# Gates of the third branch: four in plain float32 among the attention steps, four behind the second branch

## The chip, the cores and the metric

The kernel runs on one core of a Trainium2 chip. The metric is the device time of one execution in microseconds, the median of three runs. Its parts that matter here: TensorE (PE in the profile, with the load of weights as PEld), VectorE (DVE), ScalarE (ACT) and SyncE (SP, which here only issues transfers).

## The reference, cut to what matters

The program is two blocks. The first (a convolution and state-space mixer and a mixture of experts) is not touched. The second has two layers; each computes, from the normed input `h` of 256 tokens by 1024:

```python
z = h @ w_in[l]
(cq, ckv, kpe, gq, gk, gv, glr, gr, su, gates) = split_in(z)
o_a = mla_mixer(...)   # attention with 8 heads
o_b = gla_mixer(...)   # linear attention in chunks of 64
o_c = s5_mixer(su, ...)   # a diagonal state-space scan over time
g = jax.nn.sigmoid(gates + gate_b[l]).reshape(B, L, N_BRANCH, D)
merged = (g[:, :, 0] * (o_a @ w_br_mla[l])
          + g[:, :, 1] * (o_b @ w_br_gla[l])
          + g[:, :, 2] * (o_c @ w_br_s5[l]))
x = x + merged @ w_out[l]
h2 = rms_norm(x, norm2_g[l])
x = x + jnp.square(jax.nn.relu(h2 @ w_ff1[l])) @ w_ff2[l]
```

`gates` has 3 x 1024 columns, which the kernel computes as 24 tiles of 128 columns, gate0 to gate23: eight for each of the three branches.

## The kernel before, in words

Everything is kept with features on the 128 partitions and the 256 tokens along the row. A "unit" (`UNITS`) is one column tile of `h @ w_in`: eight products over the 1024 features into one PSUM bank, which ScalarE or VectorE then empties ("drains"). In plain float32 each product of the program shows in the trace as two matmuls, so a gate is 16 rows of L183.

Units are woven into 30 steps (`weave`). Each step has two phases of the attention (`main`: project, heads, scores, mask, exp, prob, turns of the probabilities, then the linear attention) and one of the state-space scan (`space`: per pair of state tiles u the phases demod, scan, out). `TILES` says how many units a step issues. TensorE runs with `leading=True`: it issues a step's units before the step's other work. ScalarE has `settled=True`: it drains a step's units at the end of that step, behind the step's exp and behind `table(u)`, which makes the sines for the next scan. TensorE's units have a ring of two PSUM banks, pb0 and pb1 (`ring`), so a unit can start only when the unit two before it has been drained. The queues run in order: what stands behind a waiting instruction on its engine waits too.

The steps that matter below, with their TensorE work before: step 14 gate7, outputs(3) (L2133); step 15 gate8, the turn of the second probability block (L178, "turn_p1"); step 16 gate9, then attend(1) (L183 with 64 columns out), scores(2) (L1982), inputs (L2121); step 21 gate14, turn_p3; step 22 gate15, attend(3). From step 23 on the first branch's products go in (`FIRST_BRANCH`). VectorE copies a turned block out of PSUM (L2656, "keep_p") ahead of the next scan, and copies attend's result (L2577).

Behind the steps come the second branch (8 products of 4 feature tiles, plain float32), gate16 to gate23, the third branch, and the output projection and feed-forward part. Gate16 to gate23, the third branch and all that follows are computed in split form: both operands are cut into a high and a low float32r part (ScalarE makes the high part by a copy, VectorE the low one by a subtraction), and a product is three matmuls in float32r. The cuts need room: ring slots 4 and 5 and raw slots take the high parts.

Weights come over SyncE's queue into four ring slots (`Slots`, `layer_sp`); a slot is filled again when its last reader is done, which SyncE waits for in the written order. The feed-forward weights follow as blocks j = 0 to 17 (j < 2 is the output projection); block 1 goes into slot 1, block 2 into slot 0. For each block ScalarE makes the high part (`ff_high`, L2269) and VectorE the low part (`ff_low`, L2276), and only then TensorE starts it.

## Time and profile before

| | |
|---|---|
| median of 3 runs | 2359.14 us (2359.01 to 2359.3) |
| the profiled execution | 2360.49 us, of it the span 2358.7 us |
| PE busy | 1990.1 us, 84% of the span |
| DVE busy | 1108.1 us, 47% |
| ACT busy | 746.7 us, 32% |
| mean granted clock of TensorE | 0.923 |

The profile page gives busy times of one execution over the whole program; the second block's two layers lie behind 1333 us of the span. In the layers, the attention steps of layer 0 run from about 1354 to 1587 us, those of layer 1 some 506 us later. A timeline row is: start in us, duration in us, engine, line, operation, output and inputs, and in brackets how long the engine had been idle before it and what it had waited for. Runs of equal instructions are merged into one row with their count.

### The profile page before, as it was taken

Reading aid. Unit: us, or ns where it says so; the run is one execution under the profiler, and the core shown is the slowest. Engines: PE = TensorE matmul, PEld = TensorE weight load, DVE = VectorE, ACT = ScalarE, POOL = GpSimd, SP = SyncE. Lnnn points to the kernel's source line nnn. Section 1 sums busy time; section 2 is a strip of 40 time slices with the busy share of each in tenths; the row PEclk is TensorE's granted clock in tenths of the full one; section 3 lists DMA queues with packets and bytes.
Section 4 is the critical chain, followed back from the end, with each engine's and each line's share of the span. In section 5 each row is a group of like instructions: output and inputs, shape, how many; then the busy total and the mean of one; then the engine's idle time right before and its main releaser. Section 6 shows DMA issues by size and latency. Waiting matters only on the chain.

```text
span 2358.7 us, 30881 instructions
## 1 busy us (share of the span) xinstructions
PE 1990.1 (84%) x12471; PEld 1467.8 (62%) x12471; DVE 1108.1 (47%) x2192; ACT 746.7 (32%) x1216; POOL 28.9 (1%) x49
## 2 busy tenths in 40 slices
PE   6999999878656666666666899889999999899999
PEld 4987789534323323333233576669988867689887
DVE  3988876411101111111111456767876457776854
ACT  4548863100000000000000124644554225644542
POOL 0000000000000000000000200000000200000000
PEclk9999999889778877778787999999999999899999
DMA  9545756999999999999999833323555425225552
GB/s 347 187 156 191 223 164 234 390 427 427 427 427 426 427 427 426 426 427 428 427 427 426 301 108 108 125 72 144 194 188 190 121 82 197 72 73 194 197 180 90
DMA packets 147057, 619.21 MB, mean 263 GB/s; under 512 B 6800, under 2 KB 25776, under 8 KB 122208
## 3 DMA queue, kind: packets, MB, share of 16 engines
q1 hardware_dynamic: 145504, 615.89, 66.7%
q0 software_dynamic: 1408, 1.29, 0.3%
q8 instruction: 103, 1.69, 0.3%
q14 instruction: 42, 0.34, 0.0%
HBM read 622.40 MB, written 1.05 MB: 264 GB/s over the span
## 4 chain that ended last, share of the span: by engine, by line
PE 66%; DMA 20%; DVE 7%; ACT 5%; issue 1%; SPq 1%; DVEq 0%; ACTq 0%
PE pb L183 22%; DMA ring<-in_w 11%; PE pb L423 9%; DMA ar<-in_w 7%; PE pb L1364 6%; PE pb L1339 5%; PE pb L424 4%; PE pb L1303 2%; DMA ring<-in_w_in 1%; PE pb L636 1%; PE pb L638 1%; PE pb L637 1%; PE pb L519 1%; PE pb L518 1%; PE pb L517 1%
## 5 line engine op out<-in xcount | busy, mean ns | idle before, releaser
L183 PE MATMUL pb<-ar,ring 128*128 128x256 f32 (+1 forms) x2016 | 466.7, 389 | 13.5 <-ACT ar L2358 11.1
L183 PEld LDWEIGHTS pb<-ar,ring 128*128 128x128 f32 (+1 forms) x2016 | 383.4, 193 | 83.5 <-ACT ar L2358 12.9
L423 PE MATMUL pb<-act,parts 128*128 128x512 f32 x944 | 336.4, 398 | 0.1
L1339 PE MATMUL pb<-ring,ar 128*32 128x512 f32 x1264 | 255.5, 649 | 70.1 <-DMA ring<-in_w 44.5
L424 PE MATMUL pb<-act,parts 128*128 128x256 f32 x944 | 264.9, 281 | 0.0
L1339 PE MATMUL pb<-ar 128*32 128x512 f32 x784 | 201.9, 667 | 45.2 <-DMA ar<-in_w 28.6
L2276 DVE TENSOR_TENSOR parts<-ring,parts 128x2048 fp32r<-128x2048 f32 x72 | 161.6, 2287 | 105.2 <-ACT parts L2269 105.2
L1364 PE MATMUL pb<-ring,ar 128*32 128x512 f32 x608 | 142.9, 719 | 79.2 <-DMA ring<-in_w 54.3
L423 PEld LDWEIGHTS pb<-act,parts 128*128 128x128 f32 x944 | 177.4, 188 | 39.8 <-DVE parts L2276 0.4
L1586 DVE TENSOR_TENSOR ar<-ar,pb 128x512 f32<-128x512 f32 x16 | 11.0, 688 | 380.9 <-PE pb L1339 380.9
L424 PEld LDWEIGHTS pb<-act,parts 128*128 128x128 f32 x944 | 178.3, 189 | 3.5
L1421 ACT ACTIVATE ar<-pb 128x512 f32<-128x512 f32 x16 | 9.6, 597 | 534.3 <-PE pb L1364 534.3
L1339 PEld LDWEIGHTS pb<-ring,ar 128*32 128x32 f32 x1264 | 66.2, 118 | 177.6 <-issue 176.0
L183 PE MATMUL pb<-ar 128*128 128x128 f32 x512 | 126.7, 420 | 40.9 <-DVE ar L1560 38.7
L183 PEld LDWEIGHTS pb<-ar 128*128 128x128 f32 x512 | 123.4, 335 | 55.4 <-DVE ar L1560 52.3
L2269 ACT ACTIVATE parts<-ring 128x2048 fp32r<-128x2048 f32 x72 | 133.6, 1904 | 60.8 <-PE pb L424 60.8
L1364 PE MATMUL pb<-ar 128*32 128x512 f32 x416 | 115.1, 722 | 44.0 <-DMA ring<-in_w 25.3
L1596 DVE COPY ar<-pb 128x512 f32<-128x512 f32 x16 | 11.1, 692 | 252.0 <-PE pb L1364 252.0
L1364 PEld LDWEIGHTS pb<-ring,ar 128*32 128x32 f32 x608 | 36.2, 129 | 136.4 <-issue 135.4
L1339 PEld LDWEIGHTS pb<-ar 128*32 128x32 f32 x784 | 49.8, 121 | 101.8 <-issue 101.8
L1415 ACT ACTIVATE ar<-pb 128x512 f32<-128x512 f32 x16 | 9.6, 597 | 321.8 <-PE pb L1339 321.8
L912 DVE SCALAR_TENSOR_TENSOR ar<-ar,par 128x256 f32<-128x256 f32 x240 | 101.9, 478 | 0.0
(473 smaller groups left out, 3443.6 us busy)
## 6 DMA issues: line engine op xcount, KB each, us to landing
ring<-in_w SPq DMA_DIRECT2D x109, 2048.0 KB, 29.1
ar<-in_w SPq DMA_DIRECT2D x72, 2048.0 KB, 30.0
ring<-in_w_in SPq DMA_DIRECT2D x36, 2048.0 KB, 8.8
ring<-in_w_ff SPq DMA_DIRECT2D x32, 2048.0 KB, 7.9
ring<-in_w_ada SPq DMA_DIRECT2D x12, 2048.0 KB, 14.2
ring<-in_w SPq DMA_DIRECT2D x10, 1024.0 KB, 12.6
ring<-in_w_ssm_out SPq DMA_DIRECT2D x4, 2048.0 KB, 8.2
ring<-in_w_out SPq DMA_DIRECT2D x4, 2048.0 KB, 7.8
```

The lines of the kernel that those rows point to most:

```text
L183: ins = e.matmul(out, l, r, start=(i == 0), stop=(i == len(pairs) - 1))
L423: e.matmul(p, wh, both, start=first, stop=False)
L424: return e.matmul(k.pb[b][:, 0:T], wl, xh, start=False, stop=False)
L517: e.matmul(k.pb[b][:, 0:T], wh[:, kt, c], m_.nh[:, kt, :], start=(kt == 0), stop=False)
L518: e.matmul(k.pb[b][:, 0:T], wl[:, kt, c], m_.nh[:, kt, :], start=False, stop=False)
L519: ins = e.matmul(k.pb[b][:, 0:T], wh[:, kt, c], m_.nl[:, kt, :], start=False, stop=(kt == 7))
L912: made[m] = o.done(e.scalar_tensor_tensor(uc[:, m, :], ut[:, m, j:j + T], cw[:, m, j:j + 1], uc[:, m, :], ALU.mult, ALU.add), k.s("taps") ...
L1303: ins = e.matmul(moe_sum(k, m), v.yb[:, 128 * m:128 * m + 128], v.swt, start=(q == 0 and m % 2 == 0), stop=(q >= QUADS - 1 and m % 2 == 1) ...
L1339: ins = e.matmul(k.pb[b][32 * j:32 * j + 32, :], v.xg[:, kt, 32 * j:32 * j + 32], w[j][:, kt, :], start=(kt == 0), stop=(kt == 7))
L1364: ins = e.matmul(k.pb[yb[c]][32 * j:32 * j + 32, :], v.ht[:, kt, 32 * j:32 * j + 32], w[j][:, kt, 512 * c:512 * c + 512], start=(kt == 0), ...
L2269: o.done(o.e.activation(high[:, 4 * i:4 * i + 4, :], raw[:, 4 * i:4 * i + 4, :], ACT.Copy), k.s("ff_high"))
L2276: o.done(o.e.tensor_tensor(low[:, 4 * i:4 * i + 4, :], raw[:, 4 * i:4 * i + 4, :], high[:, 4 * i:4 * i + 4, :].bitcast(F32), ALU.subtract) ...
```

## The change

The gates of the third branch are no longer computed in split form: gate16 to gate23 are plain float32 units like the others. Gate16 to gate19 are issued within the steps; `TILES` now puts two units in steps 14, 15 and 21 and one in step 24. Gate20 to gate23 stay behind the second branch. The cuts of gate weights and of `n` on ScalarE and VectorE go away (12 large ScalarE and 12 large VectorE instructions in both layers together, of which 4 and 4 stay, for the third branch's weights), as do the `gate_high` and `gate_low` copies. In a step from 10 on with two units, ScalarE drains the first of them at the start of the step instead of the end. All 24 gate tiles get a place of their own, so gates no longer wait for the branch products; the merged sum takes the place of gates 0 to 7. The order of the weight loads and their slots change.

```diff
@@ -1693,7 +1693,7 @@
 SPACE = [("make", _u) for _u in range(3)] + [(_p, _u) for _u in range(8) for _p in ("demod", "scan", "out")] + [("last", _u) for _u in range(3)]
 PHASES += [("rest", 0)] * (2 * len(SPACE) - len(PHASES))
 
-TILES = [2, 2, 2, 3, 2, 1, 1, 3, 2, 1] + [1, 1, 0] + [1] * 10 + [0] * 7
+TILES = [2, 2, 2, 3, 2, 1, 1, 3, 2, 1, 1, 1, 0, 1, 2, 2, 1, 1, 1, 1, 1, 2, 1, 0, 1] + [0] * 5
 
 FIRST_BRANCH = [0] * 23 + [1, 1, 1, 1, 2, 2, 0]
 
...
@@ -1703,6 +1703,10 @@
     for step, tiles in enumerate(TILES):
         if leading:
             units.more(tiles)
+        if settled and step > 9 and tiles > 1:
+            units.more(1)
+            units.settle()
+            tiles -= 1
         main(*PHASES[2 * step])
         first_branch(step)
         space(*SPACE[step])
...
@@ -1711,7 +1715,7 @@
         main(*PHASES[2 * step + 1])
         if settled:
             units.settle()
-    units.upto("gate15")
+    units.upto("gate19")
 
 
 def first_branch_of(step):
...
@@ -1729,7 +1733,7 @@
         self.oa, self.ob, self.oc = k.tiles(8, 4), k.tiles(12, 4), k.tiles(16, 4)
         self.cq, self.ckv, self.gq, self.gk, self.gr, self.su = (k.tiles(at, n) for at, n in ((20, 3), (23, 2), (25, 2), (27, 2), (29, 4), (33, 4)))
         self.gv = k.flat(37, 1024).rearrange("p (t n) -> p t n", t=2)
-        self.gate = k.tiles(41, 24)
+        self.gate = [k.tiles(at, 1)[:, 0, :] for at in (*range(41, 57), *range(20, 25), 91, 92, 89)]
         self.kpe = k.misc[:, 192:256].rearrange("p (t n) -> p t n", t=2)
         self.lr = k.tiles(89, 1)[:, 0, :]
 
...
@@ -1763,10 +1767,9 @@
         self.p = {n: f[:, 16 * i:16 * i + 16] for i, n in enumerate(names)}
         self.p["mag"], self.p["ph"] = k.misc[:, 32:48], k.misc[:, 48:64]
 
-        self.mg, self.tmp, self.mgl, self.mgh = k.tiles(20, 8), k.tiles(28, 2), k.act[:, 60:68, :], k.act[:, 68:76, :]
+        self.mg, self.tmp, self.mgl, self.mgh = k.tiles(41, 8), k.tiles(28, 2), k.act[:, 60:68, :], k.act[:, 68:76, :]
         self.nh, self.nl = k.act[:, 8:16, :], k.act[:, 16:24, :]
-        self.gate_high = [k.act[:, 79 - m, :] for m in range(8)]
-        self.gate_low, self.oc_high, self.oc_low = k.act[:, 0:8, :], k.act[:, 33:37, :], k.act[:, 16:20, :]
+        self.oc_high, self.oc_low = k.act[:, 33:37, :], k.act[:, 16:20, :]
         self.high = [k.act[:, 24 + m, :] for m in range(32)]
         self.low = [k.act[:, (56 + m if m < 24 else m - 24), :] for m in range(32)]
         self.both = [both_halves(k, 56 + m if m < 24 else m - 24, 24 + m) for m in range(32)]
...
@@ -1782,7 +1785,7 @@
     return {"kpe0": v.kpe[:, 0, :], "kpe1": v.kpe[:, 1, :], "gv0": v.gv[:, 0, :], "gv1": v.gv[:, 1, :], "lr": v.lr[0:16, :]}[name], None
 
 
-CUTS = [("gate16", 3, 4, [8, 512]), ("gate20", 1, 5, [8, 512]), ("w_br_s5_2", 0, 2, [4, 1024])]
+CUTS = [("w_br_s5_2", 0, 1, [4, 1024])]
 
 
 def as_parts(k, i, shape):
...
@@ -1795,10 +1798,7 @@
     name, raw, high, shape = CUTS[b]
     i, count = k.held[l, name]
     o.e.wait_ge(*k.at(f"layer_slot{i}", count))
-    if b < 2:
-        o.e.wait_ge(*k.at("ob", 2 * l + 2))
-    else:
-        o.e.wait_ge(*k.at("mm_branch", 24 * l + 16))
+    o.e.wait_ge(*k.at("mm_branch", 24 * l + 8))
     s = shape[0] // 2
     for half in range(2):
         o.done(o.e.activation(as_parts(k, high, shape)[:, s * half:s * half + s, :], k.slot(raw, [128] + shape)[:, s * half:s * half + s, :], ACT.Copy), k.s("cut_high"))
...
@@ -1862,9 +1862,9 @@
         last = next((n for n in range(at + 1, NUNIT) if UNITS[n][1]), NUNIT) - 1
         slots.load(e, name, i, [128, 8, c1 - c0], w_tile(a["w_in_2"][l], 0, 8, c0, c1), unit_done(l, last))
 
-    def branch(br, i):
+    def branch(br, i, used):
         name = BRANCHES[br][0]
-        slots.load(e, name, i, [128, 4, 1024], w_tile(a[name][l], 0, 4, 0, 1024), ("mm_branch", 24 * l + 8 * br + 8))
+        slots.load(e, name, i, [128, 4, 1024], w_tile(a[name][l], 0, 4, 0, 1024), used)
 
     columns("cq0", 0)
     columns("ckv1", 1)
...
@@ -1875,17 +1875,17 @@
     columns("gk0", 2)
     columns("gv0", 1)
     columns("lr", 2)
-    columns("gate0", 3)
+    columns("gate0", 1)
+    columns("gate4", 3)
     slots.load(e, "lr_gate", 0, [16, 256], a["gla_w_gate_2"][l], ("mm_gate", l + 1))
-    columns("gate4", 1)
     columns("gate8", 2)
+    columns("gate12", 1)
     slots.load(e, "glu", 0, [128, 4, 512], w_tile(a["s5_w_glu_2"][l], 0, 4, 0, 512), ("mm_glu", 4 * l + 4))
-    columns("gate12", 3)
-    branch(0, 1)
-    branch(1, 2)
     columns("gate16", 3)
-    columns("gate20", 1)
-    branch(2, 0)
+    columns("gate20", 2)
+    branch(0, 1, ("mm_branch", 24 * l + 24))
+    branch(1, 3, ("mm_branch", 24 * l + 16))
+    branch(2, 0, ("mm_branch", 24 * l + 24))
     slots.load(e, "raw", 3, [128, 8, 512], ff_source(a, l, 0), ("ff_low", 2 * (NSPLIT * l + 1)))
     for j in range(1, NSPLIT):
         if j < 3:
...
@@ -1907,7 +1907,7 @@
 
     def unit_parts():
         for i, (name, cols, at, wide, on) in enumerate(UNITS):
-            if cols and i < AT["gate16"]:
+            if cols:
                 w = landed(name, [128, 8, cols[1] - cols[0]])
             b = ring.take(("unit", l, i))
             if i < NLEAD:
...
@@ -1926,16 +1926,6 @@
                 for j in range(8):
                     e.wait_ge(*k.at("n_in", 8 * l + j + 1))
                     ins = e.matmul(k.pb[b][0:wide, 0:T], w[:, j, at:at + wide], n[:, j, :], start=(j == 0), stop=(j == 7))
-            elif i >= AT["gate16"]:
-                cut = (i - AT["gate16"]) // 4
-                wl, wh = (as_parts(k, s, CUTS[cut][3]) for s in CUTS[cut][1:3])
-                c = slice(at, at + 128)
-                for j in range(8):
-                    e.wait_ge(*k.at("cut_low", 6 * l + 2 * cut + j // 4 + 1))
-                    e.wait_ge(*k.at("gate_low", 8 * l + j + 1))
-                    e.matmul(k.pb[b][:, 0:T], wh[:, j, c], v.gate_high[j], start=(j == 0), stop=False)
-                    e.matmul(k.pb[b][:, 0:T], wl[:, j, c], v.gate_high[j], start=False, stop=False)
-                    ins = e.matmul(k.pb[b][:, 0:T], wh[:, j, c], v.gate_low[:, j, :], start=False, stop=(j == 7))
             elif name[:-1] in ("kpe", "gv"):
                 ts = slice(128 * int(name[-1]), 128 * int(name[-1]) + 128)
                 ins = k.group(e, k.pb[b][:, 0:wide], [(n[:, j, ts], w[:, j, at:at + wide]) for j in range(8)])
...
@@ -2264,7 +2254,7 @@
         o.e.wait_ge(*k.at("ff_low", 2 * (NSPLIT * l + 1)))
         o.e.wait_ge(*k.at("mm_branch", 24 * l + 24))
     else:
-        o.e.wait_ge(*k.at("mm_unit", NUNIT * (l + 1)))
+        o.e.wait_ge(*k.at("ob", 2 * l + 2))
     for i in range(2):
         o.done(o.e.activation(high[:, 4 * i:4 * i + 4, :], raw[:, 4 * i:4 * i + 4, :], ACT.Copy), k.s("ff_high"))
 
...
@@ -2353,9 +2343,14 @@
                 acc = k.pb[k.bank["unit", l, i]][:, 0:T]
                 if name.startswith("gate"):
                     m = int(name[4:])
-                    if m >= 16:
-                        e.wait_ge(*k.at("branch", 24 * l + 8))
-                    o.done(e.activation(v.gate[:, m % 16, :], acc, ACT.Sigmoid, bias=k.par(f"gateb{l}")[:, m:m + 1]), k.s("unit_ac"))
+                    if m == 16:
+                        e.wait_ge(*k.at("mm_q", 4 * l + 4))
+                        e.wait_ge(*k.at("mm_kv", 4 * l + 4))
+                    elif m == 21:
+                        e.wait_ge(*k.at("roped", 4 * l + 4))
+                    elif m == 23:
+                        e.wait_ge(*k.at("mm_gate", l + 1))
+                    o.done(e.activation(v.gate[m], acc, ACT.Sigmoid, bias=k.par(f"gateb{l}")[:, m:m + 1]), k.s("unit_ac"))
                 else:
                     to, func = unit_place(v, name)
                     o.done(e.activation(to, acc, func), k.s("unit_ac"))
...
@@ -2454,16 +2449,10 @@
     e.wait_ge(*k.at("s5_phase", l + 1))
     angle(0)
     weave(units, main, space, lambda step: None, settled=True)
-    cut_high(k, o, l, 0)
-    e.wait_ge(*k.at("mm_out", 8 * l + 8))
-    for m in range(8):
-        if m == 7:
-            e.wait_ge(*k.at("oc", l + 1))
-        o.done(e.activation(v.gate_high[m], v.n[:, m, :], ACT.Copy), k.s("gate_high"))
-    cut_high(k, o, l, 1)
+    e.wait_ge(*k.at("oc", l + 1))
     for m in range(4):
         o.done(e.activation(v.oc_high[:, m, :], v.oc[:, m, :], ACT.Copy), k.s("oc_high"))
-    cut_high(k, o, l, 2)
+    cut_high(k, o, l, 0)
     units.upto("gate23")
     ff_high(k, o, l, 0)
     for m in range(8):
...
@@ -2778,7 +2767,7 @@
     o.done(o.after(t2).tensor_tensor(v.ct[0], v.ct[0], wide[0], ALU.subtract), k.s("s5_c"))
     def branch(br, m):
         at = 24 * l + 8 * br + m
-        acc, g = k.pb[k.bank["branch", at]][:, 0:T], v.gate[:, (8 * br + m) % 16, :]
+        acc, g = k.pb[k.bank["branch", at]][:, 0:T], v.gate[8 * br + m]
         e.wait_ge(*k.at("mm_branch", at + 1))
         after_unit(k, e, l, f"gate{8 * br + m}")
         if br == 0:
...
@@ -2798,18 +2787,14 @@
         e.wait_ge(*k.at("mg_high", 8 * l + m + 1))
         o.done(e.tensor_tensor(v.mgl[:, m, :], v.mg[:, m, :], v.mgh[:, m, :].bitcast(F32), ALU.subtract), k.s("mg_low"))
 
-    cut_low(k, o, l, 0)
-    after_unit(k, e, l, "gate15")
-    for m in range(8):
-        e.wait_ge(*k.at("gate_high", 8 * l + m + 1))
-        o.done(e.tensor_tensor(v.gate_low[:, m, :], v.n[:, m, :], v.gate_high[m].bitcast(F32), ALU.subtract), k.s("gate_low"))
-    for m in range(8):
-        branch(1, m)
-    cut_low(k, o, l, 1)
     for m in range(4):
         e.wait_ge(*k.at("oc_high", 4 * l + m + 1))
         o.done(e.tensor_tensor(v.oc_low[:, m, :], v.oc[:, m, :], v.oc_high[:, m, :].bitcast(F32), ALU.subtract), k.s("oc_low"))
-    cut_low(k, o, l, 2)
+    for m in range(5):
+        branch(1, m)
+    cut_low(k, o, l, 0)
+    for m in range(5, 8):
+        branch(1, m)
     units.upto("gate23")
     ff_low(k, o, l, 0)
     for m in range(8):
```

Three places show how the change moves instructions. In all of them pb0 and pb1 are the two PSUM banks of the units.

TensorE in layer 0, step 14 to the inputs of step 16, before. L183 with 128x256 x8 is a gate (gate7, gate8, gate9), L2133 is outputs(3), L178 is turn_p1, L183 with 64x128 is attend(1), L1982 is scores(2), L2121 is inputs:

```order
L183 MATMUL pb1<-ar,ring 128x256 x8
L2133 MATMUL pb4<-ar 32x256 x8
L183 MATMUL pb0<-ar,ring 128x256 x8
L178 MATMUL pb7<-const,ring 128x128 x4
L183 MATMUL pb1<-ar,ring 128x256 x8
L183 MATMUL pb5<-ring,ar 64x128 x4
L1982 MATMUL pb6<-ring 128x256 x2
L1982 MATMUL pb7<-ring 128x256 x2
L2121 MATMUL pb2<-ar 128x256 x4
```

The same stretch of TensorE after the change (outputs(3) is now L2123, scores(2) L1972, inputs L2111):

```order
L183 MATMUL pb1<-ar,ring 128x256 x8
L183 MATMUL pb0<-ar,ring 128x256 x8
L2123 MATMUL pb4<-ar 32x256 x8
L183 MATMUL pb1<-ar,ring 128x256 x8
L183 MATMUL pb0<-ar,ring 128x256 x8
L178 MATMUL pb7<-const,ring 128x128 x4
L183 MATMUL pb1<-ar,ring 128x256 x8
L183 MATMUL pb5<-ring,ar 64x128 x4
L1972 MATMUL pb6<-ring 128x256 x2
L1972 MATMUL pb7<-ring 128x256 x2
L2111 MATMUL pb2<-ar 128x256 x4
```

Gate8 now stands ahead of outputs(3), and gate9 and gate10 both stand ahead of turn_p1; gate11 stands where gate9 was.

ScalarE in layer 0, from the exp of step 14 to the drain of gate10, after the change (before, one drain less stood at the start, and gate8 was drained only behind the angle; L2388 is the exp, L2423 to L2425 the table of sines, L2353 a gate's drain, L2418 the angle):

```order
L2353 ACTIVATE ar<-pb1,par 128x256 [waits s_mm_unit]
L2388 ACT_TABLE_LOAD
L2388 ACTIVATE ring,ar<-ring,ar 128x128 [waits s_yc_low]
L2388 ACTIVATE ring,ar<-ring,ar 128x128 x3
L2423 ACTIVATE ar<-ar 128x512 [waits s_dt]
L2424 ACT_TABLE_LOAD
L2424 ACTIVATE ar<-ar 128x512 [waits s_ac_layers]
L2425 ACTIVATE ar<-ar,misc 128x512
L2353 ACT_TABLE_LOAD
L2353 ACTIVATE ar<-pb0,par 128x256 [waits s_mm_unit]
L2353 ACTIVATE ar<-pb1,par 128x256 [waits s_mm_unit]
```

Gate7 is drained ahead of the exp, gate8 behind the table of sines (where gate7 was before), and gate9 right behind gate8.

TensorE in steps 21 and 22, before (gate14, turn_p3 as two rows of L178, gate15, attend(3)):

```order
L183 MATMUL pb0<-ar,ring 128x256 x8
L178 MATMUL pb7<-const,ring 128x128 x4
L178 MATMUL pb5<-const,ring 128x128 x4
L183 MATMUL pb1<-ar,ring 128x256 x8
L183 MATMUL pb6<-ring,ar 64x128 x8
```

And after (gate16, gate17, turn_p3, gate18, attend(3)):

```order
L183 MATMUL pb0<-ar,ring 128x256 x8
L183 MATMUL pb1<-ar,ring 128x256 x8
L178 MATMUL pb7<-const,ring 128x128 x4
L178 MATMUL pb5<-const,ring 128x128 x4
L183 MATMUL pb0<-ar,ring 128x256 x8
L183 MATMUL pb6<-ring,ar 64x128 x8
```

Gate17 now stands between gate16 and the turn.

SyncE's last loads of a layer, before (L1895 are the feed-forward blocks from j = 1 on; s_mm_unit counts the units, s_ada_columns the branch products, s_cb the glu products, s_low the low parts):

```order
L1842 DMA ring<-in_w_br_gla_2 128x4x1024 [waits s_mm_unit]
L1842 DMA ring<-in_w_in_2 128x8x512 [waits s_mm_unit]
L1842 DMA ring<-in_w_in_2 128x8x512 [waits s_ada_columns]
L1842 DMA ring<-in_w_br_s5_2 128x4x1024 [waits s_cb]
L1842 DMA ring<-in_w_out_2 128x8x512 [waits s_mm_unit]
L1895 DMA ring<-in_w_out_2 128x8x512 [waits s_mm_unit]
L1895 DMA ring<-in_w_ff1_2 128x8x512 [waits s_ada_columns]
```

And after:

```order
L1842 DMA ring<-in_w_in_2 128x8x512 [waits s_mm_unit] x2
L1842 DMA ring<-in_w_br_mla_2 128x4x1024 [waits s_mm_unit]
L1842 DMA ring<-in_w_br_gla_2 128x4x1024 [waits s_mm_unit]
L1842 DMA ring<-in_w_br_s5_2 128x4x1024 [waits s_cb]
L1842 DMA ring<-in_w_out_2 128x8x512 [waits s_ada_columns]
L1895 DMA ring<-in_w_out_2 128x8x512 [waits s_ada_columns]
L1895 DMA ring<-in_w_ff1_2 128x8x512 [waits s_ada_columns]
```

The load of block 1 waited for the last gate before, and waits for the last product of the third branch now, like that of block 2.

## Rows read from the trace of the kernel before

**Rows 1.** Part 1 of the page: busy time of the engines.
```profile
PE 1990.1 (84%) x12471; PEld 1467.8 (62%) x12471; DVE 1108.1 (47%) x2192; ACT 746.7 (32%) x1216; POOL 28.9 (1%) x49
```

**Rows 2.** Windows: stretch, length, busy of PE, PEld, DVE, ACT, POOL; clock; DMA.
```profile
1490.00:1510.00 20.00, 13.40 (x59) 9.42 (x58) 16.18 (x30) 10.65 (x21) 0.00 (x0) 0.83 0.29 105
1604.00:1627.00 23.00, 23.00 (x192) 22.92 (x191) 12.83 (x15) 6.93 (x9) 0.00 (x0) 1.00 0.26 93
...
1504.00:1506.00 2.00, 2.00 (x6) 1.57 (x5) 1.97 (x5) 1.97 (x4) 0.00 (x0) 0.50 0.00 0
```

**Rows 3.** Timeline of TensorE, layer 0, steps 14 to 16 and 21 to 22.
```profile
1486.77 3.72 PE L183 MATMUL pb<-ar,ring 128*128 128x256 f32 x16
1493.60 1.92 PE L2133 MATMUL pb<-ar 128*32 128x256 f32 x16 [3.11 <-DVE ar L2746]
...
1499.40 0.66 PE L178 MATMUL pb<-const,ring 128*128 128x128 f32 x4 [0.23 <-DVE ring L2636]
1503.32 6.58 PE L183 MATMUL pb<-ar,ring 128*128 128x256 f32 x16 [3.26 <-ACT ar L2358]
...
1541.09 1.09 PE L178 MATMUL pb<-const,ring 128*128 128x128 f32 x8 [0.92 <-DVE ring L2636]
1544.48 6.49 PE L183 MATMUL pb<-ar,ring 128*128 128x256 f32 x16 [2.30 <-ACT ar L2358]
```

**Rows 4.** Timeline of TensorE, layer 1, the same two gates.
```profile
2008.75 6.46 PE L183 MATMUL pb<-ar,ring 128*128 128x256 f32 x16 [3.26 <-ACT ar L2358]
...
2049.79 6.42 PE L183 MATMUL pb<-ar,ring 128*128 128x256 f32 x16 [2.29 <-ACT ar L2358]
```

**Rows 5.** Timeline of ScalarE, layer 0: two drains, and the exponentials of step 19.
```profile
1502.79 0.47 ACT L2358 ACTIVATE ar<-pb,par 128x256 f32<-128x256 f32 x1
...
1530.04 1.28 ACT L2403 ACT_TABLE_LOAD   x1 [6.82 <-PE pb L1982]
...
1543.95 0.47 ACT L2358 ACTIVATE ar<-pb,par 128x256 f32<-128x256 f32 x1
```

**Rows 6.** Timeline of VectorE, layer 0: copies out of PSUM.
```profile
1505.17 0.68 DVE L2656 COPY ring<-pb 128x512 f32<-128x512 f32 x1
...
1552.08 0.42 DVE L2577 COPY ar<-pb 128x256 f32<-128x256 f32 x1 [1.99 <-PE pb L183]
...
1564.64 1.28 DVE L2691 COPY ar<-pb 128x512 f32<-128x512 f32 x2
```

**Rows 7.** Timeline of TensorE, layer 0: gate0, and steps 24 and 26.
```profile
1448.08 3.72 PE L183 MATMUL pb<-ar,ring 128*128 128x256 f32 x16 [1.01 <-DMA ring<-in_w_in]
...
1560.87 2.00 PE L2080 MATMUL pb<-ring,ar 64*128 64x64 f32 x32
...
1571.17 1.92 PE L2133 MATMUL pb<-ar 128*32 128x256 f32 x16 [2.02 <-DVE ar L2746]
```

**Rows 8.** Timeline of TensorE: second branch, first split gate, third branch's start.
```profile
1587.18 17.53 PE L183 MATMUL pb<-ar,ring 128*128 128x256 f32 x80 [0.18 <-ACT ar L2452]
1604.37 0.47 PE L1936 MATMUL pb<-act,parts 128*128 128x256 f32 x1
...
1627.59 0.28 PE L2163 MATMUL pb<-act,parts 128*128 128x256 f32 x1
```

**Rows 9.** Timeline of SP, ACT, DVE and PE behind the third branch; page's part 6.
```profile
1639.30 112.27 SPq L1895 DMA_DIRECT2D ring<-in_w_ff  x11
...
1643.38 3.71 ACT L2269 ACTIVATE parts<-ring 128x2048 fp32r<-128x2048 f32 x2
...
1645.38 4.49 DVE L2276 TENSOR_TENSOR parts<-ring,parts 128x2048 fp32r<-128x2048 f32 x2 [1.45 <-ACT parts L2269]
...
1666.44 0.42 DVE L2827 TENSOR_TENSOR act<-ar,act 128x256 fp32r<-128x256 f32 x1
...
1667.07 0.28 PE L425 MATMUL pb<-act,parts 128*128 128x256 f32 x1
...
ring<-in_w_out SPq DMA_DIRECT2D x4, 2048.0 KB, 7.8
```

10 lines of the change are left out of this document (5 added, 5 removed).

## The prediction

> **What bounds the kernel now.** I read the page first: TensorE is busy 84% of the span [rows 1]. That average hides two kinds of stretches, so I took windows next. Where the split gates run, TensorE is busy 23.00 of 23 us at full clock; in steps 14 to 16 it is busy 13.40 of 20 us at a mean clock of 0.83 [rows 2]. So in the first kind every matmul removed is time gained, and in the second an added matmul may be free, if it falls where TensorE waits. Then the timelines of TensorE, ScalarE and VectorE for those steps [rows 3 to 7] tell what it waits for: 3.11 us for VectorE's scan, 3.26 us and 2.30 us for ScalarE's drain of a gate (the PSUM bank of the gate two before), 2.02 us for the last scan. Behind both waits for ScalarE the gate takes 6.4 to 6.6 us instead of 3.7 [rows 3, 4]: the granted clock in it is 0.50, which is the 1.2 GHz of the two levels 1.2 and 2.4 [rows 2]. Last, the timeline behind the third branch [rows 9], where VectorE, ScalarE and the weight loads set the time and not TensorE.
>
> The change touches both layers alike, and layer 1 repeats the waits of layer 0 to 0.1 us [rows 3, 4], so I work out layer 0 and double it.
>
> **Cost of one gate.** The second branch and half of glu are 80 matmuls in 17.53 us [rows 8], 0.219 us each, so a plain gate of 16 is 3.5 us in a dense stretch; alone between other work it is 3.6 (3.72 to the modelled end) [rows 3]. Eight split gates take 1604.37 to 1627.59 = 23.2 us [rows 8], 2.9 each. So a plain gate is 0.6 us dearer than a split one; what is to be gained is place.
>
> **Term 1, behind the second branch: -9.2 us.** 23.2 us of split gates go, 4 x 3.5 = 14.0 us come. The cuts that went along (ScalarE and VectorE) lay beside TensorE's full stretch and are worth nothing. What stays for the third branch (one cut, four small copies) is done while the second branch and gates 20 to 23 run.
>
> **Term 2, gate0: -1.0 us.** Gate0 waited 1.01 us for its weights [rows 7], which stood behind kv's slot. They now take slot 1, which is free when gv1 is done, three steps earlier. TensorE's outputs(1) feed VectorE from there, which idles then, so all of it passes on.
>
> **Term 3, steps 14 to 16: +4.2 us.** Gate8 goes into the 3.11 us wait ahead of outputs(3): 3.6 us there push outputs(3) by some 0.4, for which nobody waits yet, and gate9 takes gate8's place. Gate9's bank is free (gate7 is drained at the start of step 14). But gate10 needs gate8's bank, and ScalarE drains gate8 where it drained gate7 before, behind exp and the table of sines: 1502.79 [rows 5]. So gate10 starts at 1503.3, where gate9 started, after a wait of some 4 us, and I give it gate9's 6.5 us at the low clock. It ends at 1509.8, where attend(1) could start before. Now turn_p1 (0.6) and gate11 (3.6) stand ahead of attend(1): +4.2 us on TensorE. Worse for VectorE: its copy of the turned block ran at 1505.17 without a wait [rows 6] and now has to wait for turn_p1, to 1510.4: +5.2 us, and the scan, the mask and the exp of step 17 stand behind it. Up to scores(3) TensorE is the later one, and ScalarE's exponentials of step 19 had waited 6.82 us for it [rows 5]. So +4.2 goes through ScalarE (eb, exp, table, drain) to the drain at 1543.95, now at about 1548.1.
>
> **Term 4, steps 21 and 22: +4.6 us.** The same again: gate17 needs gate15's bank and starts where gate15 did before, plus term 3: 1544.48 + 4.2 = 1548.7, after a wait of some 4.4 us, again at the low clock. The turn (1.0) was done before gate15 and now comes behind gate17, and gate18 (3.6) stands ahead of attend(3), for which VectorE waits [rows 6]: +4.6.
>
> **Term 5, step 24: +1.7 us.** Gate19 (3.6) goes ahead of a branch product and of the inner products, which end at 1562.8 [rows 7]; VectorE copies these from 1564.64 without a wait [rows 6]. Slack 1.8, so VectorE comes 1.8 later at worst, 1.7 by my count of the hand-overs, and TensorE waited for its scan anyway (2.02 us) [rows 7]: the delay passes on.
>
> **Term 6, the load of block 1: +3.2 us.** Its slot is now the one that holds the high part of the third branch's weights, so the load starts with that of block 2, at the third branch's end: 1639.3 in the old times [rows 9]. It lands 7.8 us later (the median of such loads) [rows 9], at 1647.1. ScalarE cut that block from 1643.38 on; it now starts 3.7 later, and VectorE's low part with it. TensorE itself needs block 1 only some 0.5 us before it is ready. But VectorE then works without a pause on h, n and the squares, up to the last low part of n, which ended at 1666.86, 0.2 before the product that needs it (the pair ahead of L425 at 1667.07, 0.35 us long) [rows 9]. Of 3.7 us VectorE absorbs 0.2 and TensorE 0.3: +3.2. The bounds are 0 (the load hidden) and 3.7.
>
> **Sum.** -9.2 - 1.0 + 4.2 + 4.6 + 1.7 + 3.2 = +3.5 us a layer, +7.0 in both. The profiled execution took 2360.5 us, so it would be 2367.5; it lies 1.4 above the median of the runs, 2359.1, and against that I say 2366.1 us.
>
> **What costs nothing.** The separate gate tiles take away a wait of ScalarE that was over when reached. The first branch's weights are asked for at gate15's end in step 20 and used in step 23, the second's at gate19's end in step 24 and used behind step 29. A step takes about 6.9 us (1503.32 to 1544.48 for six [rows 3]), so the steps give some 20 and 35 us, where a load lands in about 8. Without that cover a late one would cost its lateness in full.
>
> **The clock.** The trace has a wait of 3.11 us with full clock behind it and two, of 3.26 and of 0.92 + 2.30, with the low one [rows 3]. My two waits are longer than any of these, with no other work inside, so I take the low clock for both; the other end is the full clock, 2.9 us less for each of four gates, 11.6 in all. The Trainium skill (TensorE: Matmul & The Clock Gate, section "What's actually happening") says that the throttled state is the default and that activity releases it. By that rule the gate put into the 3.11 us wait speaks for the full clock, and the new gathered wait against it. The trace agrees in that the work behind each 6.5 us gate runs at full clock again.
>
> **Rivals.**
> (a) The waits fill up. If the second gate of a step found its bank empty, gates 16 to 19 would cost only what the idle time does not hold: 3.11 + 3.26 + 0.92 + 2.30 + 2.02 = 11.6 of 14.4 us, so +2.8 instead of 10.5 for terms 3 to 5. Then a layer is at -4.2 and the time 2350.7. For it speaks that the earlier drain is made for this; against it that gate8 and gate15 are still drained behind the sines.
> (b) The clock stays at 2.4 GHz in the four gates: 2366.1 - 11.6 = 2354.5. For it: the first idle is filled. Against: rows of 3.26 and 2.30 us that lost it.
> (c) Block 1's load is hidden: 2366.1 - 6.4 = 2359.7. Against it: ScalarE's cut began at once when it was free.
> (d) TensorE loses its clock once more, in the first group of the hidden layer, where it now waits for one low part of n after another (five pairs of 0.35 us in about 4.8 us). The price is again 2.9 a layer: 2371.9. It decides if that stretch is as empty as the one that lost the clock in step 21, where 1.1 us of work stood between waits of 0.92 and 2.30 us [rows 3]; it is near that, so it can go either way.
> (e) The change does not do what it says, since ScalarE empties a gate sooner that nobody waits for: that is my forecast's own mechanism, and has no time of its own.
>
> **Chances.** My sum 0.55, (a) 0.10, (b) in whole 0.05, (c) or part of (b) 0.14, (d) 0.16. A measurement of this kernel tells about 0.2% from no change, 4.7 us: faster is below 2354.4, slower above 2363.9. Faster: (a) and half of (b), 0.13. Same: the rest of (b), (c), and 0.08 of my own case with some of the clock back, 0.25. Slower: 0.62. The range that should hold the time 8 times in 10 is 2357 to 2373; my own case alone is 2362 to 2369.
>
> **What would show it.** In the new trace of layer 0: gate9 straight behind outputs(3), then some 4 us idle for ScalarE's drain and a gate of 6.5 us ahead of turn_p1; VectorE's copy of the turned block waiting about 5 us; in step 21 a wait of more than 4 us between two gates; no DMA wait at gate0; the second branch starting about 9 to 10 us later; 14 us of plain gates behind it; ScalarE's first cut of block 1 waiting for a DMA, and the first product group of the hidden layer stretched by 3 us. I am wrong in terms 3 and 4 if the second gate starts without a wait or at full clock, and in term 6 if the cut of block 1 starts as early as before.

## The result, and the profile after

The changed kernel takes 2363.8 us (median of 22 runs, 2359.84 to 2368.16); the kernel before, on the same chip, 2359.3 us (22 runs, 2351.29 to 2362.95). The ratio is 1.0018, with a 95% interval of 1.0012 to 1.0024: some 4.5 us slower. I had said 2366.1, with 7.0 us lost against the profiled execution. The profiled execution of the changed kernel has a span of 2361.7 us, 3.0 more than before.

The busy times, first part of the page:

```profile
PE 2001.3 (85%) x12343; PEld 1471.4 (62%) x12343; DVE 1085.6 (46%) x2168; ACT 730.6 (31%) x1194; POOL 28.9 (1%) x49
```

TensorE has 128 matmuls fewer and is busy 11 us longer, VectorE and ScalarE are busy 22 and 16 us less [rows 1]. None of this tells the time. It is found between milestones. I use four: the start of a layer's first q projection (S), the start of the second branch (B), the start of the third branch (T), and the end of the layer (the next S, or the span's end). S, B and T of layer 0 after, with one row of term 2 and one of term 5 (timeline of TensorE; start, duration, engine, line, operation; in brackets the idle time before and what ended it):

```profile
1386.08 5.75 PE L183 MATMUL pb<-ring,ar 128*128 128x384 f32 x16
...
1446.65 3.69 PE L183 MATMUL pb<-ar,ring 128*128 128x256 f32 x16 [0.41 <-ACT ar L2356]
...
1577.44 1.92 PE L2123 MATMUL pb<-ar 128*32 128x256 f32 x16 [0.98 <-DVE ar L2735]
...
1593.45 31.35 PE L183 MATMUL pb<-ar,ring 128*128 128x256 f32 x144 [0.18 <-ACT ar L2447]
1624.45 0.47 PE L2153 MATMUL pb<-act,raw 128*128 128x256 f32 x1
```

The same milestones, layer 0 / layer 1, in us, for every kernel of this study, each from its own profiled execution. Each figure is one start less another (the changed kernel: 1593.45 - 1386.08 = 207.37); in the kernel before S stood at 1386.88 and 1892.20, B and T of layer 0 as in [rows 8].

| kernel | S to B | B to T | T to end | median |
|---|---|---|---|---|
| before | 200.3 / 200.2 | 40.4 / 40.4 | 264.6 / 225.9 | 2359.3 |
| changed | 207.4 / 207.3 | 31.0 / 31.0 | 267.0 / 232.0 | 2363.8 |
| changed, high part in the first branch's slot | 207.4 / 207.3 | 31.0 / 31.0 | 263.5 / 228.5 | 2359.1 |
| changed, second gate behind the turn | 206.0 / 205.9 | 31.0 / 31.0 | 268.4 / 230.3 | 2360.6 |
| changed, no sooner drain | 210.7 / 212.9 | 31.0 / 31.0 | 267.5 / 230.3 | 2370.2 |
| changed, useless work in the waits | 204.1 / 204.1 | 31.0 / 31.0 | 267.2 / 231.9 | 2360.3 |
| changed, drains ahead of exp in 14, 20 | 198.4 / 198.4 | 31.0 / 31.0 | 268.5 / 231.6 | 2346.9 |
| ... with the slot too | 198.3 / 198.2 | 31.0 / 31.0 | 265.3 / 227.3 | 2337.0 |
| ... and the drain of step 17 | 200.6 / 200.8 | 31.0 / 31.0 | 266.7 / 227.6 | 2344.4 |
| ... slot, 14, 20, and gate 20 in step 26 | 204.1 / 202.4 | 28.4 / 28.4 | 265.3 / 226.1 | 2343.4 |
| before, plain gates behind the branch | 200.4 / 200.7 | 44.8 / 44.8 | 263.1 / 226.1 | 2367.9 |
| before, gate 0 in slot 1 | 197.7 / 197.5 | 40.4 / 40.4 | 263.4 / 225.9 | 2354.5 |
| before, drains ahead of exp in 14, 20 | 201.9 / 201.7 | 40.4 / 40.4 | 266.5 / 228.3 | 2364.9 |
| ... with useless work in the waits | 197.9 / 197.7 | 40.4 / 40.4 | 263.4 / 225.8 | 2353.8 |

So before to after: +7.07 and +7.04 up to the second branch, -9.4 twice to the third, +2.4 and +6.1 behind it, and 0.8 less ahead of layer 0. The sum is 14.1 - 18.8 + 8.5 - 0.8 = 3.0, the difference of the spans.

Steps 14 to 16 and 21 to 22 of layer 0 after (timeline of TensorE, [rows 3] answers to it):

```profile
1485.31 7.17 PE L183 MATMUL pb<-ar,ring 128*128 128x256 f32 x32
1492.42 1.92 PE L2123 MATMUL pb<-ar 128*32 128x256 f32 x16
1494.27 3.72 PE L183 MATMUL pb<-ar,ring 128*128 128x256 f32 x16
1501.87 5.22 PE L183 MATMUL pb<-ar,ring 128*128 128x256 f32 x16 [3.88 <-ACT ar L2353]
1506.93 0.60 PE L178 MATMUL pb<-const,ring 128*128 128x128 f32 x4
1507.37 3.62 PE L183 MATMUL pb<-ar,ring 128*128 128x256 f32 x16
1510.92 0.66 PE L183 MATMUL pb<-ring,ar 128*64 128x128 f32 x8
...
1545.76 5.41 PE L183 MATMUL pb<-ar,ring 128*128 128x256 f32 x16 [4.31 <-ACT ar L2353]
...
1555.43 1.15 PE L183 MATMUL pb<-ring,ar 128*64 128x128 f32 x16
```

Gates 7 and 8 run back to back, outputs(3) has no wait any more, gate 9 follows; then TensorE stands 3.88 us for the bank of gate 8. ScalarE had been free to empty it: it drained gate 7, waited 4.47 us for VectorE at the exponentials, and came to gate 8 only behind these and the sines (timeline of ScalarE after; the first row is gate 7, the second the first exponential, the last gates 8 and 9 together):

```profile
1489.07 0.47 ACT L2353 ACTIVATE ar<-pb,par 128x256 f32<-128x256 f32 x1 [2.04 <-PE pb L183]
...
1495.31 0.40 ACT L2388 ACTIVATE ring<-ring,ar 128x128 f32<-128x128 f32 x1 [4.47 <-DVE ar L2619]
...
1501.35 0.84 ACT L2353 ACTIVATE ar<-pb,par 128x256 f32<-128x256 f32 x2
```

VectorE's copies of the turned blocks, without a wait before [rows 6], wait now (timeline of VectorE after):

```profile
1507.57 0.69 DVE L2645 COPY ring<-pb 128x512 f32<-128x512 f32 x1 [3.76 <-PE pb L178]
...
1551.64 1.29 DVE L2645 COPY ring<-pb 128x512 f32<-128x512 f32 x2 [3.95 <-PE pb L178]
```

Windows (stretch, length, busy of PE, PEld, DVE, ACT, POOL; then the granted clock; DMA). First the two ends of the low stretch in step 15 of the changed kernel, in half microseconds. A mean of 0.53 between 1.00 ahead and 0.50 behind puts the fall at 1501.5; the clock is back at 1504.9:

```profile
1501.50:1502.00 0.50, 0.13 (x1) 0.13 (x1) 0.50 (x2) 0.50 (x2) 0.00 (x0) 0.53 0.00 0
...
1504.50:1505.00 0.50, 0.50 (x3) 0.35 (x3) 0.00 (x0) 0.00 (x0) 0.00 (x0) 0.55 0.00 0
```

The two ends of the low stretch at the same place of the kernel before, by the same reckoning 1502.3 and 1509.2:

```profile
1502.00:1502.50 0.50, 0.00 (x0) 0.00 (x0) 0.50 (x2) 0.50 (x1) 0.00 (x0) 0.83 0.00 0
...
1509.00:1509.50 0.50, 0.50 (x3) 0.44 (x2) 0.50 (x2) 0.00 (x0) 0.00 (x0) 0.85 0.00 0
```

Then the changed kernel behind its third branches. In the last three of these windows the clock is low where the kernel before had full clock. The one ahead of them, at 1638, shows what TensorE did before the clock fell: 1.24 of 2 us busy.

```profile
1638.00:1640.00 2.00, 1.24 (x6) 0.83 (x6) 1.93 (x6) 0.69 (x2) 0.00 (x0) 1.00 0.95 346
...
1642.00:1644.00 2.00, 2.00 (x11) 2.00 (x11) 0.00 (x0) 0.00 (x0) 0.00 (x0) 0.50 1.05 390
...
2148.00:2150.00 2.00, 2.00 (x11) 2.00 (x11) 0.00 (x0) 0.00 (x0) 0.00 (x0) 0.50 1.05 389
2174.00:2176.00 2.00, 2.00 (x7) 1.61 (x6) 1.12 (x1) 2.00 (x2) 0.00 (x0) 0.50 0.20 75
```

Behind the third branch, ScalarE's cut of block 1 and VectorE's low part of it, after ([rows 9] answers to them):

```profile
1644.23 3.72 ACT L2259 ACTIVATE parts<-ring 128x2048 fp32r<-128x2048 f32 x2 [3.69 <-DMA ring<-in_w_out]
...
1646.24 4.50 DVE L2266 TENSOR_TENSOR parts<-ring,parts 128x2048 fp32r<-128x2048 f32 x2 [5.25 <-ACT parts L2259]
```

### The profile page after: what moved, and what is told of

It reads as the page before. It is cut to its first block, busy times and chain, and to the rows that moved or that the text cites. A ratio compares the mean times of both kernels' runs of the same rounds, so it can differ in the third digit from the quotient of the medians.

```text
span 2361.7 us, 30439 instructions
## 1 busy us (share of the span) xinstructions
PE 2001.3 (85%) x12343; PEld 1471.4 (62%) x12343; DVE 1085.6 (46%) x2168; ACT 730.6 (31%) x1194; POOL 28.9 (1%) x49
## 4 chain that ended last, share of the span: by engine, by line
PE 65%; DMA 20%; DVE 8%; ACT 5%; issue 1%; SPq 1%; DVEq 0%; ACTq 0%
PE pb L183 24%; DMA ring<-in_w 11%; PE pb L423 9%; DMA ar<-in_w 7%; PE pb L1364 6%; PE pb L1339 5%; PE pb L424 4%; PE pb L1303 2%; PE pb L636 1%; PE pb L638 1%; PE pb L637 1%; DVE parts L2266 1%; PE pb L517 1%; PE pb L519 1%; PE pb L518 1%
## 5 line engine op out<-in xcount | busy, mean ns | idle before, releaser
L183 PE MATMUL pb<-ar,ring 128*128 128x256 f32 x2272 | 516.3, 384 | 17.6 <-ACT ar L2353 16.4
L183 PEld LDWEIGHTS pb<-ar,ring 128*128 128x128 f32 x2272 | 427.1, 191 | 93.0 <-ACT ar L2353 18.3
L1339 PE MATMUL pb<-ar 128*32 128x512 f32 x784 | 201.7, 667 | 45.3 <-DMA ar<-in_w 28.7
L183 PE MATMUL pb<-ar 128*128 128x128 f32 x512 | 126.8, 421 | 40.9 <-DVE ar L1560 38.7
L183 PEld LDWEIGHTS pb<-ar 128*128 128x128 f32 x512 | 123.4, 335 | 55.4 <-DVE ar L1560 52.3
```

What stands on the lines that cost most here:

```text
L183: ins = e.matmul(out, l, r, start=(i == 0), stop=(i == len(pairs) - 1))
L1339: ins = e.matmul(k.pb[b][32 * j:32 * j + 32, :], v.xg[:, kt, 32 * j:32 * j + 32], w[j][:, kt, :], start=(kt == 0), stop=(kt == 7))
```

## The experiments

Every kernel was timed beside the kernel before in the same session (2359.2 to 2360.5 us there).

### 1. The load of block 1 (term 6)

```
-    columns("gate20", 2)
-    branch(0, 1, ("mm_branch", 24 * l + 24))
+    branch(0, 2, ("mm_branch", 24 * l + 24))
+    columns("gate20", 1)
-CUTS = [("w_br_s5_2", 0, 1, [4, 1024])]
+CUTS = [("w_br_s5_2", 0, 2, [4, 1024])]
```

> The changed kernel with one thing undone: the high part of the third branch's weights again lies in the slot that the first branch's weights leave, so that the load of the hidden layer's block 1 waits only for gate 23, not for the end of the third branch. My term 6 says 3.2 us a layer (3.5 by the milestones of the new trace), so 6.4 to 7.0 us less than the changed kernel's 2363.8: 2356.8 to 2357.4 us, ratio to the kernel before 0.999. ScalarE's first cut of block 1 starts about 3.7 us sooner against the third branch's end, without a DMA wait, and the granted clock stays 1.00 from the third branch's end to the first product group of the hidden layer in both layers (its new drops there would be the price of VectorE's and ScalarE's delay). Rival, the load is hidden by VectorE anyway: within 1 us of 2363.8. Rival, the drops of the clock there have another cause: 2360 or more, with drops still in the trace.

2359.07 us, ratio to before 0.9997 (0.9988 to 1.0006). T to the end is 3.5 us shorter in both layers, everything ahead of T as it was. ScalarE's cut no longer waits for the DMA, and VectorE waits 1.45 us for it as before [rows 9]:

```profile
1642.80 3.70 ACT L2259 ACTIVATE parts<-ring 128x2048 fp32r<-128x2048 f32 x2
...
1644.80 4.49 DVE L2266 TENSOR_TENSOR parts<-ring,parts 128x2048 fp32r<-128x2048 f32 x2 [1.45 <-ACT parts L2259]
```

So the slot is worth 3.5 us a layer, near the 3.2 of term 6; the median fell 4.7 instead of 7, with a profiled execution that came to layer 0 2.3 us later than the changed kernel's. The 3.5 us are not the load alone, since falls of the clock went with it (in layer 0 the one at 1642, in layer 1 the one at 2174); term 6 below takes them apart. One half of my expectation failed: the drop of the clock is gone from layer 0, but in layer 1 the first of the two is still there, so it isn't the load's (a window of this kernel, columns as above):

```profile
2146.00:2148.00 2.00, 2.00 (x11) 2.00 (x11) 1.33 (x1) 2.00 (x2) 0.00 (x0) 0.50 0.74 268
```

### 2. ScalarE's drains ahead of the exponentials (terms 3 and 4)

```
+        if settled and step in (14, 20):
+            units.more(tiles)
+            units.settle()
+            tiles = 0
-        if settled and step > 9 and tiles > 1:
+        elif settled and step > 9 and tiles > 1:
```

> The changed kernel, but ScalarE drains all gates of steps 14 and 20 at the start of the step, ahead of the exponentials (the table for the sigmoid is loaded there anyway), not behind the sines. TensorE's order is unchanged. My theory for terms 3 and 4: the second gate of steps 15 and 21 waits 3.9 and 4.3 us for that drain, then runs 1.5 and 1.7 us longer at the low clock, and both the wait and the clock pass on as +2.5 and +3.25 us a layer against the kernel before. So the two waits go, the gates take 3.6 to 3.7 us, VectorE's copies of the turned blocks no longer wait (3.76 and 3.95 us now), and a layer is 4.7 to 5.8 us shorter: 2352.3 to 2354.4 us. Rival, the bank is not what holds the step but VectorE's own chain (scan, demodulation): TensorE waits as long elsewhere in the step, the gain is under 2 us a layer, 2360 or more. Rival, the drain ahead of the exponentials delays these by more than it gives: slower than 2363.8.

2346.9 us, ratio 0.9945 (0.9931 to 0.9958): 16.9 below the changed kernel, where I expected 9.4 to 11.5. TensorE's order is the same, its timeline in steps 14 to 16 is not:

```profile
1485.66 7.17 PE L183 MATMUL pb<-ar,ring 128*128 128x256 f32 x32
...
1494.62 7.17 PE L183 MATMUL pb<-ar,ring 128*128 128x256 f32 x32
1501.63 0.60 PE L178 MATMUL pb<-const,ring 128*128 128x128 f32 x4
1502.23 3.72 PE L183 MATMUL pb<-ar,ring 128*128 128x256 f32 x16
1505.88 0.66 PE L183 MATMUL pb<-ring,ar 128*64 128x128 f32 x8
```

Gates 9 and 10 are one block of 7.17 us, attend(1) comes 5.4 us sooner against gate 7's start (20.22 us behind it instead of 25.61). S to B falls by 9.0 and 8.9 us, to 1.9 below the kernel before, although four plain gates more stand there. I had counted only back to the kernel before's own time; but that had the same two waits and the same low clock [rows 3], and these went too.

### 3. The sooner drain taken away

```
-        if settled and step > 9 and tiles > 1:
-            units.more(1)
-            units.settle()
-            tiles -= 1
```

> The changed kernel without ScalarE's drain of the first unit at the start of a step that has two: both are drained at the step's end, as before. What that part of the change is worth. In step 15 gate 9 then needs gate 7's bank, which is drained behind the sines of step 14, so the wait of 3.9 us moves ahead of gate 9, and gates 9 and 10 both come behind it: about +3.6 us on TensorE there, less the low clock that both places share; in step 21 gate 16 needs gate 14's bank, drained in step 19, and gate 18 needs gate 16's, drained with gate 17 behind the turn: about +1 us. Together +3 to +5 us a layer: 2370 to 2374 us. Rival (the sooner drain helps nobody, because VectorE sets the step): within 1.5 us of 2363.8.

2370.18 us, ratio 1.0045 (1.0031 to 1.0059), 6.4 slower than the changed kernel, 3.4 and 5.6 us a layer up to the second branch. TensorE stands before both gates of step 15:

```profile
1500.44 8.68 PE L183 MATMUL pb<-ar,ring 128*128 128x256 f32 x32 [7.53 <-ACT ar L2349]
```

So the sooner drain does what it says. Calling it, in rival (e), a drain for which nobody waits was wrong; it is only one drain short.

### 4. Plain gates alone (term 1's prices)

The kernel before with its eight gates 16 to 23 plain at their old place (the heart of the edit; the cuts and copies that served them on ScalarE and VectorE go too, and the gate tiles are those of the changed kernel):

```
-            elif i >= AT["gate16"]:
-                ...
-                    e.matmul(k.pb[b][:, 0:T], wh[:, j, c], v.gate_high[j], start=(j == 0), stop=False)
-                    e.matmul(k.pb[b][:, 0:T], wl[:, j, c], v.gate_high[j], start=False, stop=False)
-                    ins = e.matmul(k.pb[b][:, 0:T], wh[:, j, c], v.gate_low[:, j, :], start=False, stop=(j == 7))
```

> The kernel before with one part of the change alone: its eight split gates 16 to 23 become plain f32 gates at the same place, behind the second branch, with the weights loaded into the same slots; the steps, the drains and the load of the hidden layer's block 1 are as before. My price for a gate was 3.5 us plain and 2.9 split, with the cuts of ScalarE and VectorE worth nothing: +0.6 x 8 = +4.8 us a layer, +9.6 in both, 2368.9 us, ratio 1.004; from the second branch's start to the third branch's start 45.2 us instead of 40.4. Rival, the cuts were on the path (or VectorE comes late behind the third branch): it gains some of that back, 2362 to 2366 us.

2367.87 us, ratio 1.0035 (1.0021 to 1.0048), +8.7. B to T is 44.81 us, +4.4 a layer: 0.55 us a gate, where I had 0.6. The cuts were worth nothing there: the rest of the layer behind T differs by 1.5 and 0.2 us, and in layer 0 the kernel before had lost its clock once, at 1868, which this one did not.

### 5. The first kernel with the early drains alone

```
         for step, tiles in enumerate(TILES):
             ...
+            if settled and step in (14, 20):
+                units.more(tiles)
+                units.settle()
+                tiles = 0
```

> The kernel before with one thing alone: ScalarE drains the gates of steps 14 and 20 at the start of the step, ahead of the exponentials. The waits of 3.26 and 2.30 us [rows 3] are waits for the same two drains behind the sines, so both should go, with the low clock behind them (2.9 us each). Then attend(1) waits only for VectorE's copy of the turned block, which ends at 1505.85: about 3.8 us sooner than 1509.83; attend(3), 2 to 3 us sooner than 1550.90. So 4 to 6.5 us a layer: 2346 to 2351 us. Rival, these stretches are VectorE's and the gain is given back at outputs(7), where TensorE waited 2.02 us for the last scan: 2355 or more. Second rival, from the run before this one: all of the 9 us a layer that the same edit gave the changed kernel, 2341.

2364.9 us, ratio 1.0017 (1.0008 to 1.0027): slower. The open end of my rival ("2355 or more") holds the number, but its reason, a gain given back at outputs(7), ends at no change, and I had nothing that made the kernel slower. The mechanism worked (TensorE, steps 16 and 17; windows of the same kernel):

```profile
1498.61 3.62 PE L183 MATMUL pb<-ar,ring 128*128 128x256 f32 x16
1504.72 1.12 PE L183 MATMUL pb<-ring,ar 128*64 128x128 f32 x8 [2.49 <-DVE ring L2660]
1505.77 3.78 PE L1986 MATMUL pb<-ring 96*128 96x256 f32 x8
1509.48 2.08 PE L2125 MATMUL pb<-ar 32*128 32x256 f32 x8
1511.49 5.35 PE L183 MATMUL pb<-ar,ring 128*128 128x256 f32 x16
...
1504.00:1506.00 2.00, 1.28 (x9) 0.98 (x10) 1.97 (x4) 1.96 (x4) 0.00 (x0) 0.65 0.00 0
...
1514.00:1516.00 2.00, 2.00 (x8) 1.69 (x8) 0.06 (x1) 2.00 (x9) 0.00 (x0) 0.80 0.00 0
```

Gate 9 starts at once, and attend(1) comes 3.7 us sooner counted from S (119.28 instead of 122.95 us), as expected. But the idle time is not gone, it has moved ahead of attend(1), to VectorE's copy. The clock falls there and stays low for some 10 us of full work: scores 3.78 us instead of 1.99, inputs 2.08 instead of 1.13, a gate 5.35 instead of 3.7. That takes back 3.7 and more: S to B is 1.5 us longer a layer than in the kernel before. These 3.0 us are not the whole loss. The profiled execution is 5.9 us longer, and 4.3 of them lie behind T, in a stretch that the edit does not touch (266.5 and 228.3 us for 264.6 and 225.9), where this kernel has three falls of the clock and the kernel before one; ahead of layer 0 it is 1.4 us shorter.

### 6. Useless work in those waits

The kernel of experiment 5, with two groups of each layer multiplied twice:

```
+                for again in range(2 if name in ("gate9", "gate15") else 1):
                     ins = k.group(e, k.pb[b][0:wide, 0:T], ...)
```

> The kernel before with the early drains of steps 14 and 20, and with useless work in the waits of 2.5 and 2.1 us for VectorE that this left ahead of attend(1) and attend(3): gates 9 and 15 are multiplied twice into the same bank, 3.6 us more for TensorE each. Without the useless work it took 2364.9 us, though attend(1) came 3.7 us sooner than in the kernel before: behind the new wait the clock was low for some 10 us. If that low clock is what took the gain away, then with the waits filled the scores, the inputs and the gate behind attend(1) run at full clock (1.99, 1.13 and 3.72 us instead of 3.78, 2.08 and 5.35) and the second branch starts 2.5 to 4.5 us sooner a layer in spite of the added work: 2356 to 2360 us. Rival: TensorE is dense there otherwise and the useless 3.6 us add themselves: 2368 or more.

2353.78 us, ratio 0.9973 (0.9963 to 0.9983): 11 us faster than without the useless work, 6 faster than the kernel before. TensorE in steps 16 and 17:

```profile
1499.18 7.07 PE L183 MATMUL pb<-ar,ring 128*128 128x256 f32 x32
1506.18 0.66 PE L183 MATMUL pb<-ring,ar 128*64 128x128 f32 x8
1506.77 1.99 PE L1987 MATMUL pb<-ring 96*128 96x256 f32 x8
...
1509.75 3.72 PE L183 MATMUL pb<-ar,ring 128*128 128x256 f32 x16
```

The work behind attend(1) is back at 1.99, 1.13 and 3.72 us. So it was the clock, and with the waits filled it does not fall there. That is what the Trainium skill says (TensorE: Matmul & The Clock Gate, section "What's actually happening"): the throttled state is the default, and activity releases it. The traces agree, with 3.9 and 4.0 us a layer (201.9 to 197.9, 201.7 to 197.7) as the price up to B. The other 5.6 of the 13.0 us between the two profiled executions lie behind T (266.5 to 263.4, 228.3 to 225.8), with no useless work in them: this kernel has no fall of the clock in either layer. Why the falls behind T went too, no run here shows.

### 7. The clock's part in the changed kernel

The same useless work, in gates 9 and 16 of the changed kernel, in the waits of 3.88 and 4.31 us.

```
+                for again in range(2 if name in ("gate9", "gate16") else 1):
```

> The changed kernel with useless work in the two waits of each layer: gates 9 and 16 are multiplied twice into the same bank (the second time gives the same values), 3.6 us more work for TensorE where it waits 3.9 and 4.3 us for ScalarE's drain. It measures the clock's part alone. If the low clock in the second gate comes from TensorE's idle time ahead of it, gates 10 and 17 take 3.6 to 3.7 us instead of 5.2 and 5.4, their starts stay where they are (at most 0.5 us later), and a layer is 3.2 us shorter at most, of which the drain of the doubled gate may take some back: 2357 to 2361 us, against 2363.8. Rival, the low clock has another cause: the gates take 5.2 us or more and the time is 2363 to 2366.

2360.32 us, ratio 0.9996 (0.9987 to 1.0005). The second gate starts where it did and runs at full clock:

```profile
1504.09 3.72 PE L183 MATMUL pb<-ar,ring 128*128 128x256 f32 x16 [0.42 <-ACT ar L2354]
```

S to B is 3.25 and 3.17 us shorter: 5.22 + 5.41 - 2 x 3.72 = 3.2, to the tenth. The whole low clock of terms 3 and 4 passes on, and it is 1.5 and 1.7 us a gate, not 2.9. Of the 6.4 us of both layers the median shows 3.5; the profiled execution came to layer 0 2.3 us later.

### 8. Which engine carries terms 3 and 4

```
-        if leading:
+        if leading and step > 9 and tiles > 1:
+            units.more(tiles - 1)
+            main(*PHASES[2 * step])
+            units.more(1)
+        elif leading:
             units.more(tiles)
+            main(*PHASES[2 * step])
...
-        main(*PHASES[2 * step])
+        if not leading:
+            main(*PHASES[2 * step])
```

> The changed kernel with TensorE's second gate of steps 14, 15 and 21 behind the turn, not ahead of it; ScalarE's order is unchanged. It tells which engine carries the delay of terms 3 and 4. My sum let it pass through TensorE (attend(1) and attend(3) behind the gates), not through VectorE's copy of the turned block, which now waits 3.8 and 4.0 us: then attend(1) comes at the same time or 0.6 us sooner, and the time is 2361 to 2364 us. Rival, VectorE's wait carries it (its scan and mask come 3.8 us late): 2.5 to 3.8 us at each of two places a layer, 2349 to 2356. The wait for ScalarE's drain, now behind the turn, is still there, 3 us or more.

2360.56 us, ratio 1.0003 (0.9993 to 1.0013). VectorE's copy no longer waits:

```profile
1504.97 0.68 DVE L2651 COPY ring<-pb 128x512 f32<-128x512 f32 x1
```

Yet S to B is only 1.4 us shorter a layer, of the 3.8 + 4.0 us that VectorE gets back. TensorE carries the delay, as the prediction had it; a little more than my 0.6 at each place.

### 9. Gate 0's slot alone (term 2)

```
-    columns("gate0", 3)
+    columns("gate0", 1)
-    columns("gate4", 1)
+    columns("gate4", 3)
```

> The kernel before with gate 0's weights in slot 1 and gate 4's in slot 3, nothing else: my term 2 by itself. I took the wait of 1.01 us for the load as pure gain, 1.0 a layer, 2357.2 us. The changed kernel's trace has a wait of 0.41 us for ScalarE's drain in its place, so 0.6 a layer, 2358.0 us. A load that is no longer waited for should leave gate 0 with a wait of 0.4 for ScalarE, and no other wait changed. Rival: gate 4, now behind kv's slot, comes late: 2359.2 or more.

2354.53 us, ratio 0.9981 (0.9971 to 0.9990): -5.7, where I expected 1.2 to 2. S to B is 2.6 and 2.7 us shorter. Gate 0 explains 0.6. The rest is the clock, behind the same idle times as before (timeline of TensorE, layer 0; [rows 3] for comparison):

```profile
1494.28 3.63 PE L2133 MATMUL pb<-ar 128*32 128x256 f32 x16 [3.11 <-DVE ar L2746]
1497.84 4.86 PE L183 MATMUL pb<-ar,ring 128*128 128x256 f32 x16
...
1503.99 3.72 PE L183 MATMUL pb<-ar,ring 128*128 128x256 f32 x16 [0.86 <-ACT ar L2358]
...
1544.10 5.41 PE L183 MATMUL pb<-ar,ring 128*128 128x256 f32 x16 [2.30 <-ACT ar L2358]
```

The wait of 3.11 us left the clock at full before and takes it now. The slow work behind it ends in what had been the wait for ScalarE (0.86 us left of 3.26), and the gate behind that runs at 3.72. The same loss at a place with slack is nearly free: attend(1) comes 3.3 us sooner after S than in the kernel before, of which 1.5 are left at gate 15. Behind the same wait of 2.30 us that gate then takes 5.41 us, where it took 6.49, which gives the other 1.1. What decides at which of two equal waits the clock falls, and how soon it is back, no run here settles.

### 10. Both repairs together, and two that went too far

Experiments 1 and 2 in one kernel:

> The changed kernel with the third branch's high part in the first branch's slot and the drains of steps 14 and 20 (not 17) ahead of the exponentials. The run with step 17 as well came to 2344.4 us, and in its trace the stretch up to the second branch is 2.2 us a layer longer than without step 17 (200.6 against 198.4 us), behind a new wait of 2.11 us for VectorE with the low clock after it. So without step 17: 2344.4 - 4.4 = 2340 us, and 6.9 below 2346.9 by the other sum. Rival: the slot's gain lies in the same place as the hidden layer's drops of the clock, which this kernel has too, so it is worth 1 to 3 us only: 2344 to 2346.

2337.02 us, ratio 0.9906 (0.9890 to 0.9923), 22.9 us below the kernel before and the fastest of the study. Against experiment 2, T to the end is 3.2 and 4.3 us shorter, S to B equal, so between the milestones neither edit disturbs the other. The median lies 3 us below the 2340 of both my sums; the profiled execution came to layer 0 2.6 us sooner than that of experiment 2, which is no effect of the edits that I can name.

With the drain of step 17 also ahead of the exponentials (`step in (14, 17, 20)`), measured before the kernel above:

> The changed kernel with two things put right together: the high part of the third branch's weights in the slot of the first branch (alone worth 3.4 us a layer between milestones) and ScalarE's drains ahead of the exponentials in steps 14, 17 and 20 (14 and 20 alone brought it to 2346.9; in step 17 a wait of 1.47 us for a drain is left). If the two are independent: 2346.9 - 6.9 - up to 1.5 a layer = 2337 to 2341 us. Rival, the two share a wait, or the drain in step 17 delays the exponentials that VectorE waits for: 2342 to 2347.

2344.37 us, ratio 0.9936 (0.9923 to 0.9949): the rival's number, and in part its mechanism. Counted from S, the exponentials of step 17 start 1.1 us later than in the kernel above (128.65 for 127.58 us), VectorE's copy of the turned blocks ends 1.1 later, and attend(2), freed of the wait of 1.47 us for ScalarE, waits 2.11 us for that copy and comes 0.7 later. The larger part is the clock, which fell behind this wait: in all 2.3 and 2.5 us more up to the second branch than without the third drain:

```profile
1523.81 1.62 PE L183 MATMUL pb<-ring,ar 128*64 128x128 f32 x16 [2.11 <-DVE ring L2649]
1525.37 3.11 PE L1976 MATMUL pb<-ring 96*128 96x256 f32 x8
```

And the fastest kernel with gate 20 in step 26 (`TILES[26] = 1`, both `upto("gate19")` of the steps now `"gate20"`):

> The fastest kernel so far (high part in the first branch's slot, drains of steps 14 and 20 ahead of the exponentials: 2337.0 us) with gate 20 moved from behind the second branch into step 26, where TensorE waits 0.98 us for the last scan ahead of outputs(7). Behind the second branch it costs 3.4 us of dense work; in step 26 it costs 3.6 less the 0.98 us of idle. So 0.8 us less a layer, 1.6 in both, 2335.4 us, ratio to the kernel before 0.990, and the wait at outputs(7) gone; the distance from a layer's start to the second branch grows by 2.6 us from 198.3, the stretch from there to the third branch shrinks by 3.4 from 31.0. Rival: VectorE's chain behind outputs(7) is late by the gate's whole 3.6 us and the group norm waits in turn, nothing won or up to 2 us lost: 2337 to 2339.

2343.36 us, ratio 0.9924 (0.9910 to 0.9937), 6.3 slower than without. Neither sum had it. The wait at outputs(7) is gone, but the gate takes the PSUM bank that the next product of the first branch used, and that one now waits for VectorE's product of the bank before, behind the whole scan:

```profile
1572.33 2.82 PE L183 MATMUL pb<-ar,ring 128*128 128x256 f32 x8 [2.19 <-DVE ar L2778]
```

2.2 us of wait for 1 us filled; in layer 0 with the low clock behind it (the product takes 2.82 us for 1.99). Of the 6.3 us the layers account for 3.3 and 0.3; the rest lies ahead of layer 0, where this profiled execution was 3.2 us later.

## Why the prediction came out as it did

The direction and the places were right, and of the seven microseconds four and a half came. That the total is so near is partly luck: the stretch up to the second branch came out 4.9 us cheaper than forecast and the one behind the third branch 2.1 dearer.

- **Term 1, -9.2 us:** -9.4 in both layers. The price of a plain against a split gate was 0.55, not 0.6 (experiment 4).
- **Term 2, -1.0:** -0.63 (gate 0 at 60.57 us behind S instead of 61.20). The DMA's wait hid one of 0.41 us for ScalarE, the next release; I had not asked what was late next. That gate 0 alone is worth 5.7 us in the kernel before (experiment 9) is no part of this term: it moved the clock's fall, and the changed kernel has no wait of 3.11 us any more.
- **Term 3, +4.2:** attend(1) stands 9.05 us behind the second gate's start instead of 6.51, +2.54. The mechanism is the predicted one, wait (3.88 us for "some 4") and all. The step that failed is "I give it gate9's 6.5 us at the low clock": it took 5.22 (5.06 to the turn). In both kernels the clock fell within the wait, 1.0 us ahead of the gate before and 0.3 us after. But it was low for 6.8 us before, 1502.3 to 1509.2, and for 3.4 us after, 1501.5 to 1504.9, by the windows above. The gate lost half of what lay over it: half of 5.8 us is 2.9, half of 3.1 is 1.5. I had carried over the longer stretch; why the new one is shorter stays open. Experiment 7 measures this part alone: 1.5 and 1.7 us a gate.
- **Term 4, +4.6:** 9.67 us instead of 6.42, +3.25; the same failed size, 5.41 for 6.5.
- **Term 5, +1.7:** +1.74: against the kernel before, attend(3) came 4.53 us later and outputs(7) 6.27 (1577.44 for 1571.17). Its wait went from 2.02 to 0.98.
- **Term 6, +3.2:** ScalarE's cut waits for its load, 3.69 us in layer 0 and 4.55 in layer 1; I had worked out 3.7 for both. Layers without a fall of the clock behind T tell what the load costs. In layer 1 there are two with the late load, 230.3 us (experiments 3 and 8), and five with the early one, 225.8 to 226.1 (the kernel before, experiments 4, 6 and 9, and the last kernel of 10): 4.3 us. In layer 0 every kernel with the late load has a fall as well, so there only both together are known: 3.5 by experiment 1. That nearly the whole wait passes on was right; my upper bound of 3.7 was too low for layer 1, since I took one landing time for both layers.
- **Behind T** stand +2.4 and +6.1 in all. In layer 0 the kernel before had a fall of the clock of its own, at 1868 (worth 1.5, experiment 4), which the changed one has not. In layer 1 the changed one has two falls, and they cost 1.7 us together (232.0 for 230.3). That is rival (d)'s mechanism, with a chance of 0.16 and a price of 2.9 us a layer: it happened at one of the places I named (2174, the first group of the hidden layer in layer 1), and at one I had not, the end of the third branch. The fall at 2146 is also in experiment 1, and one like it in both layers of experiment 5, which has the early load, so it isn't the late load alone that brings it; its cause stays open.
- **What costs nothing:** TensorE never waited for the loads of the branches' weights. ScalarE did, 4.19 us in layer 0 ahead of its cut of the third branch's weights, beside TensorE's full stretch: B to T stayed 31.0 us. The place of ScalarE's drains I had read only as a rival, and there was the large item: rival (a), the waits filled up, 2350.7, was worth 0.10 to me because "gate8 and gate15 are still drained behind the sines". That was the right reading of this change. What I didn't ask is whether they have to be. A few lines move them, and the time is 2346.9.
- **Rivals (b) and (c)** are out: 5.2 to 5.4 us and not 3.7 for the gates, and 3.69 us of DMA wait at the cut. Experiments 7 and 1 give what each would have been: 2360.3 and 2359.1 us, where I had worked out 2354.5 and 2359.7.

In the sum: predicted +19.0 up to B in both layers, measured +14.1; predicted -18.4 to T, measured -18.8; predicted +6.4 behind T, measured +8.5 (the load, and falls of the clock that only rival (d) had); and 0.8 less ahead of layer 0, which is no effect of the change that I can name (this start lies between 1383.8 and 1388.4 in the kernels above).

## What to carry to other kernels

Work put into an engine's idle time is cheap only if it finds its buffer free: look for the operation that frees it, and for what its engine does ahead of that without need (here two drains behind an exponential that waited for another engine anyway, worth 17 us). A freed wait and the work to fill it belong together: the drains alone made the kernel before 5 us slower (3 of them where the drains are), the gates alone made it 4.5 us slower, both made it 12 us faster, and a wait that only moves can cost more where it arrives, in clock. And a slot that holds a value longer delays whatever is loaded into it next, however far behind in the program.

## What the runs showed of the hardware

- Idle time of TensorE can be paid twice, and useless matmuls in it can be worth their place: two repeated gates a layer made one kernel 11 us faster (2364.9 to 2353.8), of which 7.9 of 13.0 us between the profiled executions lie up to the second branch, where the waits are, and another kernel 3.5 us faster (2363.8 to 2360.3).
- The loss behind a wait of about the same length is not one number: 6.58 us for a gate behind 3.26 us (clock low for 6.8 us), 5.22 behind 3.88 (low for 3.4), and 11.2 us instead of 6.8 for scores, inputs and a gate behind 2.49 us (low for 10.2, with TensorE busy for nearly all of it). Behind one and the same wait of 2.30 us a gate took 6.49 us in one kernel and 5.41 in another. A wait of 3.11 us cost nothing in one kernel and 3.63 for 1.92 us in another that differs in one load. So a term that rests on the clock needs both ends in its range, and the time of one kernel spreads by 4 us about its median.
- A stretch need not stand still to lose the clock. Ahead of 1642 TensorE waited three times, for 0.5 us each, for VectorE's low parts, and was busy 1.24 and 1.53 of 2 us in the two windows before; ahead of 2174 it was busy 1.2 of 2. I had expected falls behind single long waits. Two other kernels were as thinly busy at the end of a third branch and kept their clock: the one without the sooner drain in layer 1 (1.54 and 0.98 of 2 us), and the kernel before in layer 0 (1.32 and 1.20, from 1640 to 1644).
